# Conformer and MoE layer in float32: the attention part written out period by period, with the next chunk's value and gate tiles inside the steps

## Chip, core and metric

One core of a Trainium2 chip. The metric is the device time of one execution, in microseconds (us). TensorE is named PE, VectorE DVE, ScalarE ACT, GpSimd POOL and the DMA queue's engine SP.

## What is computed

One encoder layer on 2048 tokens of width 1024, batch 1. The part that the change touches is everything before the experts:

```python
x = layer_norm(x, ln_in_g, ln_in_b)
proj = x @ w_in[l] + b_in[l]
a, gt = proj[..., :c1], proj[..., c1:c2]
q, k, v = proj[..., c2:c3], proj[..., c3:c4], proj[..., c4:]
conv_out = conformer_conv(a, gt, w_dw[l], ln_conv_g[l], ln_conv_b[l])
attn_out = swa_gqa_sinks(q, k, v, sinks[l])
mix = jnp.concatenate([conv_out, attn_out], axis=-1) @ w_out[l] + b_out[l]
x = layer_norm(ALPHA * x + mix, ln_mix_g[l], ln_mix_b[l])
```

`conformer_conv` is `a * sigmoid(gt)`, a causal depthwise convolution of width 31 over 512 channels, a layer norm over the channels, and silu. `swa_gqa_sinks` is attention of 8 query heads and 2 key heads of 64, in which a chunk of 64 queries sees its own and the previous 64 keys, and each head has a sink in its softmax. Behind it come a router with two levels, two experts of 32 for each token, and a last layer norm.

## The kernel before

The tokens go through in four chunks (NCH) of 512 (T), each of four token tiles of 128. All the matmuls are float32; a projection works on values split into a high and a rest part, as three matmuls for each pair (`project`, L695).

A chunk has these pieces:
- **Front.** SP loads x, DVE normalises a token tile (`ln1`), POOL makes the scaled residual in the one buffer `xb` and SP stores it to DRAM (`res_d`), PE transposes the tile (L677), ACT scales it and makes the high part `xTh`, DVE the rest `xTl` (L1231).
- **Projections.** 14 column tiles of w_in: four gate and four value tiles of the convolution by turns, four q tiles, one k tile, and the v tile, whose matmuls are 128 wide (L717). `projections` runs them as one block. In chunk 0 they are made from raw weights (ACT high, DVE rest) and stored to DRAM (`wi_d`); later chunks load them into a ring of NRING = 5 slots (SP, L408).
- **Convolution.** ACT's sigmoid and DVE's `glu` fill `u`; DVE then runs 124 taps (31 for each of four channel tiles, L1283 and L1286) into `acc`. `TAPS` sets their order: 12 of the first tile alone, then two tiles by turns, and the last 12 of the fourth alone. PE takes the mean over the channels (L797), DVE subtracts it, ACT squares, PE sums the squares (variance, L823), POOL takes the power, DVE and PE spread it (L804), DVE multiplies, and ACT's silu writes `mixc`.
- **Attention.** Eight steps (AS) of 64 queries. In a step PE makes the scores (L731, L733, L735), DVE the maximum (`softmax_max`, L1307 to L1313), ACT four exps (L1048), DVE the division (`softmax_norm`), PE transposes the probabilities (`p_transposes`, L743), ACT copies them, and in the next step PE multiplies them with the values (`attend`, L754).
- **Output.** Eight output halves of 128 tokens x 512 columns (`out_half`, L763), DVE adds the residual (`out_evac`, L1332) in one of two buffers `rt`, a second layer norm (`ln2`), its store, its transposes (L771) and the router's logits (L778).

Each engine runs its instructions in the order in which they are written. `chunk(c, has_out, has_front)` exists once for each engine: the projections of chunk c first, then the eight steps, which hold the output halves, second norms and routers of chunk c - 1 and the front of chunk c + 1. Chunks 1 and 2 are the two turns of a loop on each engine. The output of chunk 3 comes after the last step, outside. In PE's `chunk`:

```python
projections(c)
...
for a in range(AS):
    scores(c, a)
    if a:
        attend(c, a - 1)
```

## Time and profile before

| | |
|---|---|
| median of 3 runs (lowest to highest) | 1997.7 us (1993.77 to 2000.5) |
| the profiled execution | 1996.24 us |
| its span | 1994.5 us |
| PE busy | 1669.9 us (84%) |
| DVE busy | 1313.2 us (66%) |
| ACT busy | 786.0 us (39%) |
| POOL busy | 348.0 us (17%) |
| mean granted clock of PE | 0.909 of full speed |
| a projection tile's load (`ring<-wi_d`, 1 MB), issue to landing | 4.8 us |

Busy time is the time in which an engine executes an instruction, waits not counted; matmuls are pipelined, and their ends are modelled. A releaser is the instruction whose end let a waiting one start.
### The profile page before, as it was taken

What the parts mean: (1) busy time and instruction counts of PE and PEld (TensorE: products, weight loads), DVE (VectorE), ACT (ScalarE), POOL (GpSimd) and SP (SyncE); (2) the same over time, 40 slices, a digit from 0 to 9 for tenths busy, and PEclk for the clock granted to TensorE, in tenths of its full rate; (3) what the DMA queues carried; (4) which work ended last, traced back from release to release, by engine and by line L of the source; (5) the groups of instructions that cost most, each with busy time, mean ns of one, the idle gap of its engine ahead of it and who ended that gap; (6) DMA issues with size and microseconds to landing.
All of it is one profiled execution on the core that took longest, in us unless ns stands there. A gap on an engine that the chain in (4) does not pass through costs nothing.

```text
span 1994.5 us, 23761 instructions
## 1 busy us (share of the span) xinstructions
PE 1669.9 (84%) x7569; PEld 1291.2 (65%) x7570; DVE 1313.2 (66%) x1781; ACT 786.0 (39%) x1367; POOL 348.0 (17%) x333
## 2 busy tenths in 40 slices
PE   1793689787997899798729999999999999999940
PEld 0682478455864578454427888888888887788830
DVE  3599559852987658742377947564665598574947
ACT  2311430233022420221117735553554577463735
POOL 3102200220011200000022212222212121121225
PEclk9995689887998889898868999999999999999975
DMA  6882144123431241025327967996696999687965
GB/s 191 265 278 84 38 163 158 43 95 115 172 127 37 90 172 60 1 84 201 130 81 262 368 203 232 305 303 182 200 314 183 307 377 372 212 284 263 362 204 235
DMA packets 145874, 386.55 MB, mean 194 GB/s; under 512 B 17486, under 2 KB 27887, under 8 KB 138638
## 3 DMA queue, kind: packets, MB, share of 16 engines
q1 hardware_dynamic: 131662, 334.31, 46.2%
q0 software_dynamic: 14144, 51.39, 10.8%
q8 instruction: 36, 0.59, 0.1%
q14 instruction: 32, 0.26, 0.0%
HBM read 312.27 MB, written 73.40 MB: 193 GB/s over the span
## 4 chain that ended last, share of the span: by engine, by line
PE 64%; issue 12%; DVE 9%; DMA 7%; ACT 4%; POOL 3%; SPq 1%; POOLq 0%; DVEq 0%; ACTq 0%
PE bank L695 11%; PE bank L763 8%; PE bank L926 8%; PE bank L928 8%; PE bank L927 8%; DMA arena<-in_w_dram 5%; PE bank L941 4%; PE bank L943 4%; PE bank L942 3%; DVE big L1286 2%; PE bank L778 2%; PE bank L907 2%; PE bank L717 1%; ACT bank L989 1%; DVE rest L1557 1%
## 5 line engine op out<-in xcount | busy, mean ns | idle before, releaser
L1557 DVE TENSOR_TENSOR rest<-arena,high 128x1024 fp32r<-128x1024 f32 x256 | 300.4, 1220 | 57.1 <-ACT high L1128 56.5
L1286 DVE SCALAR_TENSOR_TENSOR big<-big,cols 128x512 f32<-128x512 f32 x480 | 329.6, 747 | 3.4
L926 PE MATMUL bank<-high,xeh 128*128 128x512 f32 x768 | 305.8, 398 | 13.3 <-DVE xel L1549 13.3
L928 PE MATMUL bank<-high,xel 128*128 128x512 f32 x768 | 301.2, 392 | 0.0
L927 PE MATMUL bank<-rest,xeh 128*128 128x512 f32 x768 | 300.8, 392 | 0.0
L1128 ACT CAST high<-arena 128x1024 fp32r<-128x1024 f32 x256 | 253.5, 1051 | 78.8 <-DVE big L1536 37.8
L695 PE MATMUL bank<-xTh,ring 128*128 128x512 f32 x832 | 262.5, 396 | 12.0 <-issue 7.3
L763 PE MATMUL bank<-arena,big 128*128 128x512 f32 x512 | 232.8, 610 | 4.6 <-issue 4.6
L695 PEld LDWEIGHTS bank<-xTh,ring 128*128 128x128 f32 x832 | 159.8, 192 | 47.2 <-issue 9.0
L763 PEld LDWEIGHTS bank<-arena,big 128*128 128x128 f32 x512 | 99.0, 197 | 126.2 <-issue 126.2
L926 PEld LDWEIGHTS bank<-high,xeh 128*128 128x128 f32 x768 | 145.2, 189 | 44.3 <-issue 15.5
L928 PEld LDWEIGHTS bank<-high,xel 128*128 128x128 f32 x768 | 145.2, 189 | 31.4
L695 PE MATMUL bank<-xTl,ring 128*128 128x512 f32 x416 | 164.7, 396 | 0.0
L927 PEld LDWEIGHTS bank<-rest,xeh 128*128 128x128 f32 x768 | 145.5, 189 | 29.4
L941 PE MATMUL bank<-high_w,heh 128*128 128x512 f32 x384 | 154.4, 402 | 3.3 <-DVE rest L1601 3.3
L1601 DVE TENSOR_TENSOR rest<-arena,high_w 128x1024 fp32r<-128x1024 f32 x128 | 148.2, 1219 | 6.1 <-ACT high_w L1171 6.1
L943 PE MATMUL bank<-high_w,hel 128*128 128x512 f32 x384 | 150.6, 392 | 0.0
L942 PE MATMUL bank<-rest,heh 128*128 128x512 f32 x384 | 150.3, 391 | 0.0
L559 POOL TENSOR_TENSOR rs<-ve,mhalf 128x1 f32<-128x1 f32 x32 | 33.2, 1038 | 645.5 <-DVE ve L1222 476.0
L1171 ACT CAST high_w<-arena 128x1024 fp32r<-128x1024 f32 x128 | 124.8, 1055 | 2.5 <-DMA arena<-in_w_dram 2.5
L1575 DVE TENSOR_TENSOR big<-big,bank 128x512 f32<-128x512 f32 x48 | 32.9, 685 | 123.8 <-PE bank L928 123.8
L625 POOL DMA_INDIRECT big<-x_d,idx x50 | 56.5, 1130 | 316.1 <-PE bank L907 306.0
(208 smaller groups left out, 2350.5 us busy)
## 6 DMA issues: line engine op xcount, KB each, us to landing
arena<-in_w_dram SPq DMA_DIRECT2D x96, 2048.0 KB, 14.8
ring<-wi_d SPq DMA_DIRECT2D x42, 1024.0 KB, 4.8
wi_d<-ring SPq DMA_DIRECT2D x14, 1024.0 KB, 6.4
big<-in_x_dram SPq DMA_DIRECT2D x16, 512.0 KB, 4.2
res_d<-big SPq DMA_DIRECT2D x16, 512.0 KB, 3.6
arena<-res_d SPq DMA_DIRECT2D x16, 512.0 KB, 4.3
x_d<-arena SPq DMA_DIRECT2D x16, 512.0 KB, 2.6
sum_d<-arena SPq DMA_DIRECT2D x16, 512.0 KB, 3.6
```

Source lines behind the costliest of these rows:

```text
L695: m = pe.matmul(dst, w[:, a, :], b_[:, k, :], start=(k == 0 and j == 0), stop=(k == KD - 1 and j == 2))
L763: m = pe.matmul(PR[i % 4][:, :], mt[:, k % CT, j * P:(j + 1) * P], wout[:, k, n * 512:(n + 1) * 512], start=(k == 0), stop=(k == KD - 1))
L926: pe.matmul(dst[:, :], xeh[:, k, :], wh13[s][w][:, k, :], start=(k == 0), stop=False)
L927: pe.matmul(dst[:, :], xeh[:, k, :], wl[s][w][:, k, :], start=False, stop=False)
L928: m = pe.matmul(dst[:, :], xel[:, k, :], wh13[s][w][:, k, :], start=False, stop=(k == KD - 1))
L941: pe.matmul(YB[n][:, :], heh[:, f, :], wh2[:, f, c0], start=(f == 0), stop=False)
L942: pe.matmul(YB[n][:, :], heh[:, f, :], wl[s][2][:, f, c0], start=False, stop=False)
L943: m = pe.matmul(YB[n][:, :], hel[:, f, :], wh2[:, f, c0], start=False, stop=(f == KE - 1))
L1128: act.copy(wh13[s][w][:, 2 * q:2 * q + 2, :], we[s][w][:, 2 * q:2 * q + 2, :])\
L1286: m = dve.scalar_tensor_tensor(acc[:, ct, :], u[:, ct, k:k + T], w, acc[:, ct, :], ALU.mult, ALU.add)
L1557: dve.tensor_tensor(wl[s][w][:, k2, :], we[s][w][:, k2, :], f32(wh13[s][w][:, k2, :]), ALU.subtract)\
L1601: dve.tensor_tensor(wl[s][2][:, q, :], we[s][2][:, q, :], f32(wh2[:, q, :]), ALU.subtract)\
```

## The change

The functions `chunk` are gone on all five engines. In their place stand `first_period`, `middle_period(c)` for chunks 1 and 2, and `last_period`, written out, with no loop. A period begins when the chunk's own projections are done; it ends with the projections of the next. What is moved:

- PE: `projections` is split into `gate_tile`, `a_tile`, `q_tile`, `k_tile` and `v_tile`. The gate and value tiles of chunk c + 1 stand inside steps 3 to 7 of chunk c (in middle periods 4 to 7), in the order gate, gate, value, value; q, k and v follow the last step. The output halves of chunk c - 1 stand in steps 0 to 3, two in each, and no longer one in each of seven steps. The mean moves from step 2 to step 4 (middle). `last_period` has the halves 0 to 4 of chunk 3 inside steps 6 and 7 and just behind.
- DVE: the taps of chunk c + 1 begin in step 5 of chunk c; 72 of them are done before the steps of chunk c + 1. The norms of the first two token tiles of chunk c + 2 stand between taps 56 and 72 (in the very first chunk: between 50 and 72).
- ACT: the sigmoids of the next chunk stand in the steps, between exps; silu writes in place.
- Buffers: the ring has 4 slots and not 5; `rt` has 3 and not 2; `mix[c % 2]` is `acc` or `mixc` by turns, for taps, mean, silu and output of chunk c; the squares and `x2T` have a place of their own in the arena (they shared `sg`).
- SP: the tile loads 4 to 13 of chunk c + 1 are issued behind the last store of chunk c - 1's output.

The diff's core:

```diff
-        NRING, NRAW = 5, 4
+        NRING, NRAW = 4, 4
...
+        NRT = 3
+        rt_at = wout_at + KD * D
+        rt = arena[:, rt_at:rt_at + NRT * D].rearrange("p (s n) -> p s n", s=NRT)
+        x2T = arena[:, rt_at + NRT * D:rt_at + (NRT + 1) * D].rearrange("p (k n) -> p k n", n=P)
+        sq2 = arena[:, rt_at + NRT * D:rt_at + (NRT + 1) * D].rearrange("p (s n) -> p s n", s=2)
...
-                if has_out:
-                    pe.wait_ge(S["mixc_ready"], 4 * c)
-                    pe.wait_ge(S["o_ready"], 8 * c)
-                    pe.wait_ge(S["qk_ready"], 5 * (c + 1))
-                    out_half(c - 1, 0)
-                for a in range(AS):
-                    scores(c, a)
-                    if a:
-                        attend(c, a - 1)
-                    if a == 2:
-                        if has_front:
...
+            def period(c):
+                if c == 0:
+                    load_x(1, 0)
+                    load_x(1, 1)
+                else:
+                    for j in range(NRT):
+                        load_res(c - 1, j)
+                store_res(c + 1, 0)
+                load_tile(c + 1, 0)
+                load_tile(c + 1, 1)
+                store_res(c + 1, 1)
+                load_tile(c + 1, 2)
+                load_tile(c + 1, 3)
+                load_x(c + 1, 2)
+                load_x(c + 1, 3)
+                if c:
+                    store_x2(c - 1, 0)
+                store_res(c + 1, 2)
+                if c:
+                    load_res(c - 1, 3)
+                    store_x2(c - 1, 1)
+                store_res(c + 1, 3)
+                if c + 2 < NCH:
+                    load_x(c + 2, 0)
+                    load_x(c + 2, 1)
+                if c:
+                    store_x2(c - 1, 2)
+                    store_x2(c - 1, 3)
+                for n in range(NRING, NW):
+                    load_tile(c + 1, n)
+
...
+                scores(c, 4)
+                pe.wait_ge(S["o_evac"], 8 * (c - 1) + 6)
+                gate_tile(c + 1, 0)
+                attend(c, 3)
+                pe.wait_ge(S["o_evac"], 8 * c)
+                gate_tile(c + 1, 1)
+                pe.wait_ge(S["lg_ready"], 4 * (c - 1) + 1)
+                x2_transposes(c - 1, 1)
+                router(c - 1, 1)
+                pe.wait_ge(S["lg_ready"], 4 * (c - 1) + 2)
+                conv_mean(c)
+                p_transposes(c, 4)
+
+                scores(c, 5)
+                a_tile(c + 1, 0)
+                attend(c, 4)
+                a_tile(c + 1, 1)
+                conv_variance(c)
+                pe.wait_ge(S["cv_sum"], c + 1)
+                x2_transposes(c - 1, 2)
+                router(c - 1, 2)
+                p_transposes(c, 5)
+
+                scores(c, 6)
+                pe.wait_ge(S["u_ready"], 4 * (c + 1) + 1)
+                gate_tile(c + 1, 2)
+                attend(c, 5)
+                pe.wait_ge(S["u_ready"], 4 * (c + 1) + 2)
+                gate_tile(c + 1, 3)
+                conv_broadcast(c)
+                p_transposes(c, 6)
+
+                scores(c, 7)
+                a_tile(c + 1, 2)
+                attend(c, 6)
+                a_tile(c + 1, 3)
+                pe.wait_ge(S["crs_ready"], c + 1)
+                pe.wait_ge(S["lg_ready"], 4 * (c - 1) + 3)
+                x2_transposes(c - 1, 3)
+                router(c - 1, 3)
+                p_transposes(c, 7)
+                q_tile(c + 1, 0)
+                attend(c, 7)
+                for g in range(1, GQ):
+                    q_tile(c + 1, g)
+                k_tile(c + 1)
+                v_tile(c + 1)
...
+                attend(c, 5)
+                pe.wait_ge(S["o_evac"], 8 * (c - 1) + 6)
+                out_half(c, 1)
+                p_transposes(c, 6)
+
+                scores(c, 7)
+                pe.wait_ge(S["o_evac"], 8 * (c - 1) + 7)
+                out_half(c, 2)
+                attend(c, 6)
+                pe.wait_ge(S["o_evac"], 8 * c)
+                out_half(c, 3)
+                p_transposes(c, 7)
+
+                pe.wait_ge(S["o_evac"], 8 * c + 1)
+                out_half(c, 4)
+                attend(c, 7)
+                pe.wait_ge(S["lg_ready"], 4 * c)
+                x2_transposes(c, 0)
+                router(c, 0)
+                pe.wait_ge(S["o_evac"], 8 * c + 2)
+                out_half(c, 5)
+                pe.wait_ge(S["lg_ready"], 4 * c + 1)
+                x2_transposes(c, 1)
+                router(c, 1)
+                pe.wait_ge(S["o_ready"], 8 * NCH)
+                for i in range(6, 8):
+                    pe.wait_ge(S["o_evac"], 8 * c + i - 3)
+                    out_half(c, i)
...
+            def conv_end(c, i0):
+                conv_taps(c, i0, CW * CT)
+                dve.wait_ge(S["conv_st"], CW * CT * (c + 1))
+                if c < NCH - 1:
+                    dve.tensor_copy(u[:, :, 0:HALO], u[:, :, T:T + HALO]).then_inc(S["halo_u"], 1)
 
...
+                softmax_max(c, 4)
+                conv_taps(c, 102, 106)
+                softmax_norm(c, 4)
+                conv_end(c, 106)
+                ln2(c - 1, 3)
+
+                softmax_max(c, 5)
+                conv_centre(c)
+                softmax_norm(c, 5)
+                glu(c + 1, 0)
+                conv_taps(c + 1, 0, 4)
+                glu(c + 1, 1)
+                conv_taps(c + 1, 4, 8)
+                conv_var(c)
+
+                softmax_max(c, 6)
+                conv_taps(c + 1, 8, 12)
+                softmax_norm(c, 6)
+                conv_diag(c)
+                conv_taps(c + 1, 12, 26)
+
+                softmax_max(c, 7)
+                conv_scale(c)
+                softmax_norm(c, 7)
+                glu(c + 1, 2)
+                conv_taps(c + 1, 26, 32)
+                glu(c + 1, 3)
+                conv_taps(c + 1, 32, 56)
+                if c + 2 < NCH:
+                    ln1(c + 2, 0)
+                    ln1(c + 2, 1)
+                conv_taps(c + 1, 56, 72)
+                v_evac(c + 1)
...
+            conv_taps(0, 27, 32)
+            tile_rest(13)
+            conv_taps(0, 32, 50)
+            ln1(1, 0)
+            ln1(1, 1)
+            conv_taps(0, 50, 72)
+            v_evac(0)
```

How the instructions stand. On PE, before, the end of step 0 and step 1 of the loop's chunk: transposes of the probabilities, scores of step 1, at once attend, an output half, transposes, scores of step 2 (the ISA and REGISTER_ALU rows count the loop's semaphores):

```order
L743 MATMUL bank<-ident,big 128x128 x4
L731 MATMUL bank<-big 128x128 x4
L754 MATMUL bank<-big 64x256 x2
L763 MATMUL bank<-arena,big 128x512 x8
L739 REGISTER_ALU
L743 MATMUL bank<-ident,big 128x128 x4
L733 MATMUL bank<-big 128x64
L735 MATMUL bank<-big 128x64
```

Now, behind the second gate tile in step 4 of chunk 1 (its last matmul is the first row): transposes and router of the output before, the convolution's mean, transposes of the probabilities, scores of step 5, and the first value tile begins. The second piece is the end of that tile, attend, and the start of the second value tile.

```order
L725 MATMUL bank<-xTh,ring_50 128x512
L804 MATMUL bank<-ident,arena 128x128 x8
L811 MATMUL bank<-wr,arena 128x36 x8
L817 MATMUL bank<-big,cmean 128x512 x4
L776 MATMUL bank<-ident,big 128x128 x4
L764 MATMUL bank<-big 128x128 x4
L725 MATMUL bank<-xTh,ring_51 128x512
L725 MATMUL bank<-xTl,ring_51 128x512
```

```order
L725 MATMUL bank<-xTl,ring_51 128x512
L725 MATMUL bank<-xTh,ring_51 128x512
L787 MATMUL bank<-big 64x256 x2
L725 MATMUL bank<-xTh,ring_52 128x512
L725 MATMUL bank<-xTl,ring_52 128x512
```

What moved: a tile of 24 matmuls stands between scores and attend, and the mean stands in front of the transposes that the step's softmax needs.

On DVE, before, step 1 of chunk 0: 4 taps under the exps, the division, the last 12 taps, the copy of u's edge, and a first layer norm begins:

```order
L1286 SCALAR_TENSOR_TENSOR big<-big,cols 128x512 x4
L1319 TENSOR_TENSOR den<-psum_,es 128x4
L1321 RECIPROCAL rden<-den 128x4
L1323 TENSOR_TENSOR big<-big,rden 128x512
L1286 SCALAR_TENSOR_TENSOR big<-big,cols 128x512 x12
L1374 COPY big<-big 128x4x30
L1212 BN_STATS bst<-big 128x6 x2
L1214 BN_AGGR mv<-bst 128x2
L1222 TENSOR_SCALAR ve<-mv 128x1
L1224 TENSOR_SCALAR big<-big,mv,rs 128x1024
```

Now, step 4 of chunk 1: 4 taps, the division, the last 18 taps, the copy, a second layer norm, and the maximum of step 5:

```order
L1684 SCALAR_TENSOR_TENSOR big<-big,cols 128x512 x4
L1723 TENSOR_TENSOR den<-psum_,es 128x4
L1725 RECIPROCAL rden<-den 128x4
L1727 TENSOR_TENSOR big<-big,rden 128x512
L1684 SCALAR_TENSOR_TENSOR big<-big,cols 128x512 x18
L1692 COPY big<-big 128x4x30
L1610 BN_STATS bst<-arena 128x6 x2
L1612 BN_AGGR mv<-bst 128x2
L1644 TENSOR_SCALAR ve<-mv 128x1
L1645 SCALAR_TENSOR_TENSOR arena<-arena,mv,big 128x1024
L1649 SCALAR_TENSOR_TENSOR arena<-arena,rs,big 128x1024
L1711 TENSOR_REDUCE mx<-bank 128x4
```

What moved: the last taps stand one softmax before the mean as they did, but in step 4 and 18 of them; the norm follows them.

## Rows read from the trace of the kernel before

**Rows 1.** Windows by v tile: length; busy PE, PEld, DVE, ACT, POOL; PEclk, DMA, GB/s.
```profile
63.70:147.30 83.60, 83.27 (x409) 70.63 (x409) 70.01 (x100) 16.61 (x20) 4.76 (x2) 1.00 0.81 250
147.30:345.00 197.70, 137.67 (x637) 111.19 (x637) 144.71 (x237) 52.18 (x152) 21.98 (x13) 0.76 0.31 111
345.00:570.70 225.70, 196.60 (x867) 141.12 (x867) 153.87 (x259) 57.33 (x164) 28.09 (x17) 0.89 0.31 112
570.70:789.20 218.50, 195.42 (x868) 139.13 (x867) 153.70 (x259) 57.32 (x164) 28.09 (x17) 0.91 0.27 97
789.20:990.60 201.40, 174.65 (x651) 98.92 (x650) 88.38 (x165) 38.76 (x125) 13.61 (x11) 0.89 0.24 90
```

**Rows 2.** Windows on the attention steps of chunks 1, 2 and 0.
```profile
351.00:487.30 136.30, 107.21 (x445) 67.71 (x443) 83.95 (x153) 50.46 (x154) 27.18 (x16) 0.83 0.22 79
...
577.00:706.00 129.00, 105.92 (x445) 65.84 (x443) 83.80 (x153) 45.38 (x149) 26.89 (x16) 0.85 0.21 75
...
149.00:261.30 112.30, 52.93 (x219) 39.34 (x219) 77.54 (x136) 38.37 (x133) 21.98 (x13) 0.59 0.20 77
```

**Rows 3.** Chain of waits, chunk 1's projections: start us, us, what.
```profile
261.27 73.05 PE bank L695 x312
334.32 10.67 PE bank L717 x96
```

**Rows 4.** Timeline of PE in chunk 2's steps: start us, us, instruction.
```profile
577.46 0.33 PE L733 MATMUL bank<-big 128*128 128x64 f32 x2
...
579.19 7.09 PE L763 MATMUL bank<-arena,big 128*128 128x512 f32 x16
586.12 1.04 PE L677 MATMUL bank<-ident,big 128*128 128x128 f32 x8
586.99 0.60 PE L743 MATMUL bank<-ident,big 128*128 128x128 f32 x4
587.42 1.06 PE L731 MATMUL bank<-big 128*128 128x128 f32 x8
591.48 0.65 PE L754 MATMUL bank<-big 128*64 128x256 f32 x4 [3.00 <-ACT big L1071]
...
609.43 5.91 PE L797 MATMUL bank<-big,cmean 128*128 128x512 f32 x8 [6.35 <-DVE big L1286]
...
622.04 3.67 PE L823 MATMUL bank<-cmean,big 128*128 128x1 f32 x32
...
644.84 1.98 PE L778 MATMUL bank<-wr,big 128*128 128x36 f32 x16 [0.73 <-ACT big L1008]
```

**Rows 5.** Waits of PE from 261 to 706 us: in total, times, longest.
```profile
PE bank L754 <- ACT big L1071: 22.6, 10, 3.0
...
PE bank L797 <- DVE big L1286: 12.7, 2, 6.4
```

**Rows 6.** Chain of waits at the loop's jump back.
```profile
480.35 6.96 issue
```

**Rows 7.** Timeline of ACT, chunk 3's first exp.
```profile
798.00 1.28 ACT L1048 ACT_TABLE_LOAD   x1 [17.97 <-issue]
799.30 0.37 ACT L1048 ACTIVATE big<-bank,negm 128x128 f32<-128x128 f32 x1
```

**Rows 8.** Timeline: DVE's taps, and DVE beside POOL.
```profile
165.78 9.36 DVE L1286 SCALAR_TENSOR_TENSOR big<-big,cols 128x512 f32<-128x512 f32 x14
...
374.26 9.41 DVE L1286 SCALAR_TENSOR_TENSOR big<-big,cols 128x512 f32<-128x512 f32 x12
...
649.86 2.34 POOL L566 TENSOR_TENSOR big<-big 128x1024 f32<-128x1024 f32 x1 [8.46 <-DMA res_d<-big]
...
649.97 2.24 DVE L1312 TENSOR_TENSOR sk<-sink_b,mm_ 128x4 f32<-128x4 f32 x1
```

**Rows 9.** DMA queue of SP: the issue of chunk 1's x, and landing.
```profile
128.70 1.41 SPq L362 DMA_DIRECT2D big<-in_x_dram  x2
...
big<-in_x_dram SPq DMA_DIRECT2D x2, 512.0 KB, 16.5
```

1021 lines of the change are left out of this document (678 added, 343 removed).

## Prediction

> **What bounds the kernel now.** I read the page first: TensorE is the busiest engine, 84% of the span in the table above. Then I cut the part before the experts into stretches, by the ends of the four value-projection tiles (the v tile, the last of each chunk): the busy time and the granted clock of each [rows 1]. The first stretch, chunk 0's projections, is full: PE busy 83.3 of 83.6 us at full clock. The other four are not. The two middle ones last 225.7 and 218.5 us, PE is busy 196.6 and 195.4 of them, and the clock is 0.89 and 0.91. Cut once more [rows 2], the loss lies in the eight attention steps of each chunk: clock 0.83 and 0.85 there, and 0.59 in chunk 0's steps, where nothing but the steps' own small matmuls stands and PE is busy 53 of 112 us. The experts begin after 990.6 us and their instructions are the same in both kernels.
>
> How much work PE really has, I take from rows at full clock (starts to starts). 13 projection tiles take 73.05 us, 5.6 each, and the v tile 10.7 [rows 3]. An output half takes 6.93 (579.19 to 586.12), the eight transposes of a token tile 0.87, the four of the probabilities 0.43, the scores of an even step 1.73, of an odd one 1.06, attention times values 0.65 [rows 4]. The router of a token tile takes 1.98 and the convolution's variance 3.67; its mean is half as many matmuls of an output half's shape, 3.5, its broadcast 0.9 [rows 4]. A middle stretch is then 73.0 + 10.7 + 8 x 6.93 + (4 x 1.73 + 4 x 1.06) + 8 x (0.65 + 0.43) + 4 x 0.87 + 4 x 0.87 + 4 x 1.98 + 3.5 + 3.7 + 0.9 = 182 us. **Both middle stretches hold 182 us of PE work and last 226 and 218.** The rest is waiting, 29 and 23 us by [rows 1], and matmuls at half clock after waits, about 14. The waits themselves, over both stretches [rows 5]: 22.6 us where attention times values stands straight behind the scores and waits for the probabilities' copy (3.0 each, [rows 4]), 12.7 where the mean waits for the last taps, 7.3 at the loop's jump back, which [rows 6] shows too.
>
> **The change, part by part.** *Work.* The count of matmuls, taps, copies and bytes is unchanged. Only ScalarE's table loads grow: before 13 run up to the end of attention, now 23 by the order. Ten more at 1.28 us are 12.8 us on an engine busy 57 of 225 us [rows 1]; the exp follows its load at once (798.00 + 1.28, then 799.30, [rows 7]), so I take 0.5 us a load where exp waits for it and hide the rest. The Trainium skill (ScalarE: Activation LUTs, "What ACT_TABLE_LOAD costs") has 1.28 us and a drain of 1.38 besides, 2.66 a switch; by that a middle stretch would be some 3 us longer and the total about 9 worse. The row here shows no gap behind the load, so the sum doesn't use it.
>
> *Middle stretches.* Four gate and four value tiles of the next chunk (45 us) leave the solid block and go between scores and probability transposes; after the last step stand only four q tiles, k and v (39 us). I walked PE and VectorE through one period with the prices above. PE's work between scores(a) and scores(a+1) is 11, 17, 18, 18, 20, 20, 15 and 16 us for a = 0 to 7. The softmax chain fits: in [rows 4] the scores end at 579.19 and the transposes start at 586.99 without a wait, so with a half's evacuation in it it takes at most 7.8. Attention times values now has a tile or a half ahead of it in most steps, so its 3 us waits go. VectorE has 154 us of work [rows 1] in 182, and I find it late in three places. The mean of step 4 stands behind the last 18 taps, six at 0.67 and twelve at 0.78 (9.41 for 12, [rows 8]): PE gets there 2 us early. In step 5 the chain variance, sum, transposes, router costs 1.5. Step 1's transposes wait 0.5 for a layer norm, and four routers wait 0.7 each for a copy. That is 7 us of waits; 7 more I give to half clock and to the shared slowdown described next: 182 + 14 = **196**, against 225.7 and 218.5: -29.7 and -22.5. 7 of the first are the jump back, gone with the loop.
>
> *VectorE beside POOL.* Two of the small softmax instructions take 2.24 instead of 0.16 us while POOL multiplies or adds a residual, itself 2.34 [rows 8]. The four residuals of a period stay, so this stays too; in the middle stretches most fall where VectorE has slack.
>
> *First stretch (147.3 to 345).* Here PE has only 114 us of work and VectorE decides. VectorE is less far with the taps of chunk 0 when PE ends its v tile (50 against about 86), because the layer norms of chunk 1's first two token tiles now stand ahead of them, and their x is loaded behind w_out: before, issued at 128.7 and landing 16.5 us later [rows 9]. With the four-slot ring the last store comes some 3 us later, so x lands near 144, VectorE waits about 10 us, and softmax 0 begins near 167, some 9 later than now. VectorE's busy time from 147.3 on: 144.7 before [rows 1], plus some 14 taps (10) and two more layer norms (5, an estimate: each passes twice over 1024 columns, and a tap's 512 take 0.67, [rows 8]): 160. To it I add 18 of waiting: 6 where the next scores stand behind the mean, 6 for the two first value tiles, 6 for exps. 178 against 197.7: **-20**. Ends: 168 with hardly a wait, 197 with none of the cover working.
>
> *Last stretch.* 162 us of PE work in 201.4. The last chunk's output halves 0 to 3 move into steps 6 and 7, but PE now reaches the mean of step 2 15 us before the taps are done (52 taps and two layer norms stand ahead on VectorE), waits 3 for silu and about 8 in the final layer norms and routers. 162 + 26 + 6 of half clock = 194: **-7**. Ends: 180 and 201.
>
> *Chunk 0's projections.* A ring of four slots leaves three tiles, 16.8 us, from a slot's release to its next use, and a tile's cast, subtraction and store must fit. DMA is 81% busy there [rows 1]. I take +2; ends 0 and +12. Later periods have three tiles too, but a tile load lands in about 5 us (the table above); the queue holds tiles 4 to 13 behind the stores of x2, which by my walk ends at 88 us of 196, 20 before tile 4 is used. No wait.
>
> *Sum.* -29.7 - 22.5 - 19.7 - 7.4 + 2 = -77 us. The profiled execution took 1996.2 (span 1994.5): **1919 us**; the median of the runs shown is 1997.7, 1.5 above it, which I leave aside.
>
> **Rivals.** A measurement of this kernel can tell 0.3%, 6 us, from no change.
> 1. *The waits only move* (0.17). Each step has a new neighbour to wait for, and a middle stretch keeps 37 us of waits and half clock: 182 + 37 = 219, as now with the loop's 7 us gone. -7 + 0 - 20 - 7 + 2 = -32: about 1965. For it: my walk uses durations without the small gaps between engines. Against it: the largest wait [rows 5] has one plain cause that the order removes.
> 2. *VectorE becomes the bound* (0.09). 154 us of work, 8 to 10 of slowdown beside POOL and 40 of waiting for PE in order: 205 per middle stretch, 188 in the first, no gain in the last: -21 - 14 - 10 + 2 = -43, 1953.
> 3. *The clock stays low in the steps: slower* (0.06). 143 us of a middle period's 182 now stand in the steps. At the 0.59 of chunk 0's steps [rows 2] they take 242, plus 39 and 7 of waits 288: about +62 and +70, and with the first stretch unchanged some 2120. It decides from a clock of 0.81 in the steps, where 143 / 0.81 + 39 + 7 = 222, today's mean. That is near the 0.83 and 0.85 seen; but there PE waited 3 us in every second step, in chunk 0 for most of the time. The Trainium skill (TensorE: Matmul & The Clock Gate, Part 1) says that the throttled state is the default and activity releases it; rows 1 and 2 agree, and filling the steps then raises the clock.
> 4. *It doesn't do what it says* (0.03). The order shows the tiles in the steps, but should VectorE or a load hold PE at the first of them in each period, all 45 us stay a block: about 1990 to 2000.
>
> **How the numbers follow.** The forecast's own case has 0.65: 1885 (the waits as walked, hardly any half clock, the first and last stretch near their low ends) to 1955. The range 1885 to 1965 adds rival 2 and half of rival 1, and leaves out the rest. Faster by over 0.3%: 0.65 + 0.17 + 0.09 = 0.91, less 0.01 for a rival 1 that eats all; within 0.3%: 0.04; slower: 0.06.
>
> **What would show it.** Between the ends of v tiles 1, 2 and 3: 190 to 200 us each, granted clock at or above 0.95, VectorE's busy time unchanged near 154. The wait of attention times values for the copy, 22.6 us over two stretches, should be under 6. A wait of 1 to 4 us of the mean for taps in the middle periods, about 15 in the last. The first softmax at 165 to 170 us. The last router's end near 915 instead of 990. After it 1004 us as now. I am wrong if a middle stretch lasts over 210 us, or if the time after the last router changes by over 5.

## The result, and the profile after

| | |
|---|---|
| changed kernel, median of 4 runs (lowest to highest) | 1964.4 us (1961.0 to 1965.4) |
| kernel before, beside it, median of 4 | 1999.1 us (1993.8 to 2002.5) |
| ratio, with its 95% interval | 0.983 (0.982 to 0.985) |
| its profiled execution: time, span | 1963.8 us, 1962.1 us |
| PE, DVE, ACT, POOL busy | 1659.6, 1329.7, 798.5, 351.0 us |
| mean granted clock of PE | 0.917 |

The change gains 35 us where 77 were forecast. The same windows as [rows 1], cut at the ends of the v tiles in the trace of the changed kernel (length; busy PE, PEld, DVE, ACT, POOL; PEclk, DMA, GB/s):

```profile
63.40:147.20 83.80, 83.80 (x410) 71.02 (x411) 48.71 (x65) 17.18 (x21) 4.79 (x2) 1.00 0.80 243
147.20:340.70 193.50, 126.64 (x635) 102.11 (x635) 160.72 (x251) 56.34 (x155) 35.09 (x19) 0.78 0.31 114
340.70:545.00 204.30, 193.77 (x867) 137.47 (x867) 169.17 (x270) 61.85 (x167) 30.65 (x18) 0.92 0.33 124
545.00:746.20 201.20, 189.06 (x867) 134.62 (x867) 149.16 (x249) 61.85 (x167) 18.71 (x11) 0.94 0.31 113
746.20:958.30 212.10, 184.49 (x651) 106.81 (x649) 102.59 (x186) 39.76 (x123) 13.47 (x11) 0.85 0.22 82
```

Against [rows 1] and against the forecast:

| stretch | before | forecast | after | PE idle | PE busy over its counted work |
|---|---|---|---|---|---|
| chunk 0's projections | 83.6 | 85.6 | 83.8 | 0 | |
| first | 197.7 | 178 | 193.5 | 66.9 | |
| second | 225.7 | 196 | 204.3 | 10.5 | 11.8 |
| third | 218.5 | 196 | 201.2 | 12.1 | 7.1 |
| last | 201.4 | 194 | 212.1 | 27.6 | 22.5 |

The last column is busy time less the 182 (middle) or 162 us (last) of work that the forecast counted at full clock: about what half clock costs. After the last router come 1003.8 us, as before. So the miss lies in three places: 15.5 us in the first stretch, 13.5 in the middle ones, and 18 in the last, which is even longer than before. The kernel before had such a surplus too: 14.6 and 13.4 us in its middle stretches and 12.7 in its last (174.65 busy in [rows 1] for 162 counted).

**The middle stretches** did what was forecast in kind. TensorE's waits from 256 to 701 us, the window of [rows 5] moved along:

```profile
PE bank L817 <- DVE big L1684: 9.8, 2, 5.7
PE bank L707 <- DVE xTl L1629: 4.9, 2, 2.5
PE bank L811 <- ACT arena L1235: 3.9, 5, 0.9
PE bank L707 <- DVE big L1622: 2.7, 2, 1.4
```

Attention times values (L787), which waited 22.6 us in [rows 5], is no longer among the rows with over 1 us. No run puts the tiles back behind the steps; that the new order took these waits away is read from the rows. The windows of the attention steps, as in [rows 2]:

```profile
351.00:475.00 124.00, 114.25 (x466) 74.26 (x465) 97.46 (x163) 41.77 (x130) 18.74 (x11) 0.90 0.27 99
558.00:685.00 127.00, 115.64 (x486) 76.59 (x485) 101.84 (x170) 40.43 (x120) 18.71 (x11) 0.91 0.23 85
```

The clock there is 0.90 and 0.91 against 0.83 and 0.85. Where it is not 1.0 is seen in slices of 10 us of the third stretch:

```profile
636.00:646.00 10.00, 4.27 (x12) 2.25 (x12) 9.12 (x15) 0.19 (x1) 1.48 (x1) 0.59 0.00 0
646.00:656.00 10.00, 10.00 (x45) 6.99 (x43) 5.83 (x13) 4.51 (x13) 0.04 (x1) 0.90 0.78 301
656.00:666.00 10.00, 9.80 (x60) 8.45 (x56) 7.13 (x11) 1.64 (x3) 0.00 (x0) 0.96 0.61 221
666.00:676.00 10.00, 9.25 (x43) 8.86 (x43) 0.18 (x2) 1.95 (x4) 1.02 (x1) 0.50 0.01 5
```

The first slice holds the mean's wait. In the last one TensorE is busy 9.25 of 10 us, and still at 1.2 GHz. The timeline of PE shows what stands there:

```profile
661.88 3.92 PE L826 MATMUL bank<-cmean,arena 128*128 128x1 f32 x32
666.07 1.97 PE L804 MATMUL bank<-ident,arena 128*128 128x128 f32 x8 [0.27 <-DVE cve L1746]
668.71 3.63 PE L811 MATMUL bank<-wr,arena 128*128 128x36 f32 x16 [0.68 <-ACT arena L1235]
672.15 1.09 PE L776 MATMUL bank<-ident,big 128*128 128x128 f32 x4
```

The router takes 3.63 us where it took 1.98 [rows 4]. Variance, transposes, router, probability transposes and the small scores stand in one row; in the kernel before a broadcast and an output half stood between variance and router. That half ran slow there too, 8.61 us for 6.93, but the router behind it did not.

**The first stretch**: VectorE's timeline around the v tile of chunk 0, and POOL's.

```profile
123.00 12.01 DVE L1684 SCALAR_TENSOR_TENSOR big<-big,cols 128x512 f32<-128x512 f32 x18
147.12 1.29 DVE L1610 BATCH_NORM_STATS2 bst<-big 128x6 f32<-128x512 f32 x2 [12.12 <-DMA big<-in_x_dram]
...
152.85 2.82 DVE L1622 TENSOR_SCALAR big<-big,mv,rs 128x1024 f32<-128x1024 f32 x1 [0.66 <-POOL rs L580]
155.59 2.82 DVE L1684 SCALAR_TENSOR_TENSOR big<-big,cols 128x512 f32<-128x512 f32 x1
...
158.73 17.50 DVE L1684 SCALAR_TENSOR_TENSOR big<-big,cols 128x512 f32<-128x512 f32 x20
```

```profile
152.78 2.34 POOL L587 TENSOR_TENSOR big<-big 128x1024 f32<-128x1024 f32 x1
155.20 2.67 POOL L589 TENSOR_TENSOR big<-big 128x1024 f32<-128x1024 f32 x1
160.93 2.73 POOL L587 TENSOR_TENSOR big<-big 128x1024 f32<-128x1024 f32 x1 [3.07 <-DMA res_d<-big]
163.73 2.67 POOL L589 TENSOR_TENSOR big<-big 128x1024 f32<-128x1024 f32 x1
```

The x of chunk 1 lands at 147.1, 3 us later than forecast, and VectorE has idled 12.1. Behind it POOL's residual works beside the taps. A pass that takes 0.81 us alone and a tap that takes 0.7 each take 2.82; twenty taps take 17.5 us (13.3 in a_all below, where POOL does no residual). Softmax 0 begins at 178.5, where 165 to 170 were forecast. That is 31.4 us behind x's landing; the forecast had 23 (144 to 167), and with the residual cut short (a_short_residual below) it is 23.1 (148.6 to 171.7).

**The last stretch**: TensorE's waits of over 1 us from 746 to 960 us.

```profile
PE bank L817 <- DVE big L1684: 13.4, 1, 13.4
PE bank L811 <- ACT arena L1235: 8.9, 8, 2.3
PE bank L804 <- DVE arena L1649: 2.1, 1, 2.1
PE bank L796 <- ACT big L1301: 1.6, 1, 1.6
```

The mean waits 13.4 us for taps and silu holds half 0 for 1.6: these are the forecast's 15 and about half of its 3. Half clock is another matter. From the variance's end on (832 us; the mean ended at 820) TensorE is nearly always busy and yet slow: a router takes 3.63 us, an output half 8.61 instead of 6.93.

```profile
828.68 3.78 PE L826 MATMUL bank<-cmean,arena 128*128 128x1 f32 x32
...
835.37 3.63 PE L811 MATMUL bank<-wr,arena 128*128 128x36 f32 x16 [0.67 <-ACT arena L1235]
...
843.00 8.61 PE L796 MATMUL bank<-arena,big 128*128 128x512 f32 x16
```

The windows from the end of the variance into that half, in the changed kernel and in a_taps_spread below, whose mean does not wait, are alike:

```profile
832.00:846.00 14.00, 13.06 (x53) 11.03 (x53) 2.03 (x7) 3.51 (x13) 1.01 (x1) 0.51 0.34 114
```

```profile
813.00:827.00 14.00, 13.06 (x57) 11.89 (x57) 1.82 (x8) 2.05 (x6) 1.02 (x1) 0.51 0.35 114
```

So this half clock does not come from the mean's wait.

### The profile page after: what moved, and what is told of

Same layout as the page of the kernel before. It is cut to its first block, busy times and chain, and to the rows that moved or that the text cites. A ratio compares the mean times of both kernels' runs of the same rounds, so it can differ in the third digit from the quotient of the medians.

```text
span 1962.1 us, 23063 instructions
## 1 busy us (share of the span) xinstructions
PE 1659.6 (85%) x7569; PEld 1282.4 (65%) x7570; DVE 1329.7 (68%) x1780; ACT 798.5 (41%) x1374; POOL 351.0 (18%) x333
## 3 DMA queue, kind: packets, MB, share of 16 engines
q0 software_dynamic: 14144, 51.39, 10.9%
## 4 chain that ended last, share of the span: by engine, by line
PE 65%; DVE 16%; DMA 7%; issue 5%; POOL 3%; ACT 3%; SPq 1%; POOLq 0%; DVEq 0%; ACTq 0%
PE bank L725 12%; PE bank L1153 8%; DVE big L1684 8%; PE bank L1155 8%; PE bank L1154 8%; PE bank L796 6%; DMA arena<-in_w_dram 5%; PE bank L1170 4%; PE bank L1168 4%; PE bank L1169 4%; PE bank L1134 2%; PE bank L750 2%; PE bank L811 1%; PE bank L817 1%; POOL rs L580 1%
## 5 line engine op out<-in xcount | busy, mean ns | idle before, releaser
L1684 DVE SCALAR_TENSOR_TENSOR big<-big,cols 128x512 f32<-128x512 f32 x480 | 358.9, 803 | 3.2
L1153 PE MATMUL bank<-high,xeh 128*128 128x512 f32 x768 | 305.4, 398 | 13.8 <-DVE xel L2111 13.8
L725 PE MATMUL bank<-xTh,ring 128*128 128x512 f32 x832 | 271.9, 402 | 5.1 <-DVE xTl L1629 5.1
L2137 DVE TENSOR_TENSOR big<-big,bank 128x512 f32<-128x512 f32 x48 | 32.8, 684 | 123.5 <-PE bank L1155 123.5
L656 POOL DMA_INDIRECT big<-x_d,idx x50 | 51.2, 1024 | 320.8 <-PE bank L1134 314.5
```

The source lines that it names most:

```text
L725: m = pe.matmul(dst, w[:, a, :], b_[:, k, :], start=(k == 0 and j == 0), stop=(k == KD - 1 and j == 2))
L1153: pe.matmul(dst[:, :], xeh[:, k, :], wh13[s][w][:, k, :], start=(k == 0), stop=False)
L1684: m = dve.scalar_tensor_tensor(mix[c % 2][:, ct, :], u[:, ct, k:k + T], w, mix[c % 2][:, ct, :], ALU.mult, ALU.add)
```

## The experiments

Each kernel's stretches (first, second, third, last), from the same cut at the v tiles, and its ratio to the kernel before. Two traces of equal code differ in a stretch by up to 4 us, so a difference of less is told by the ratio or not at all.

| kernel | first | second | third | last | ratio (95% interval) |
|---|---|---|---|---|---|
| before | 197.7 | 225.7 | 218.5 | 201.4 | 1 |
| changed | 193.5 | 204.3 | 201.2 | 212.1 | 0.983 (0.982 to 0.985) |
| a_x_early | 182.6 | 202.1 | 201.3 | 212.2 | 0.978 (0.976 to 0.980) |
| a_taps_early | 194.1 | 204.1 | 201.3 | 206.1 | 0.979 (0.977 to 0.981) |
| a_taps_spread | 193.1 | 204.1 | 201.2 | 196.3 | 0.975 (0.973 to 0.977) |
| a_short_residual | 180.3 | 197.3 | 198.5 | 209.1 | not comparable |
| b_short_residual | 182.1 | 224.2 | 221.9 | 201.3 | not comparable |
| a_dve_residual | 187.2 | 200.5 | 197.8 | 212.1 | 0.978 (0.975 to 0.980) |
| a_split | 196.0 | 201.3 | 201.2 | 209.3 | 0.980 (0.977 to 0.982) |
| a_mean_early | 193.7 | 200.8 | 201.5 | 209.5 | 0.983 (0.980 to 0.987) |
| a_halves_out | 194.4 | 204.2 | 201.3 | 219.7 | 0.987 (0.984 to 0.990) |
| b_unrolled | 197.7 | 222.3 | 215.3 | 201.3 | 0.998 (0.996 to 0.999) |
| a_all | 179.8 | 194.9 | 194.8 | 195.9 | 0.960 (0.958 to 0.963) |
| a_chain | 175.9 | 197.8 | 194.7 | 195.6 | 0.959 (0.956 to 0.961) |
| a_no_split | 175.9 | 197.6 | 197.7 | 196.4 | 0.963 (0.961 to 0.965) |
| a_mean_late | 175.8 | 191.1 | 191.1 | 197.6 | 0.953 (0.951 to 0.954) |

**x loaded earlier** (a_x_early). SyncE, ahead of w_out's loads:

```diff
+            load_x(1, 0)
+            load_x(1, 1)
             for i in range(NRING):
                 sp.wait_ge(tile_out[i], 16 * ((NW - 1 - i) // NRING + 1))
...
             def period(c):
-                if c == 0:
-                    load_x(1, 0)
-                    load_x(1, 1)
-                else:
+                if c:
```

> The changed kernel with one thing moved: the loads of chunk 1's first two token tiles are issued ahead of w_out's loads instead of behind them. In the changed kernel VectorE waits 12.1 us for the first of them (landing at 147.1), and then 12 us of taps stand ahead of its v evacuation. Theory A (VectorE decides the first stretch, and the late x is part of it): the 12.1 us wait goes, the stretch from v tile 0 to v tile 1 falls from 193.7 to 182 to 184 us, the whole by 9 to 12, about 1953. Theory B (the waits only move: TensorE's waits in chunk 0's steps have other causes, so VectorE's 12 us turn up as a wait elsewhere): the stretch keeps over 190 and the whole falls by less than 3.

In its timeline the first layer norm of chunk 1 starts right behind the taps, without the 12.1 us:

```profile
122.49 12.01 DVE L1683 SCALAR_TENSOR_TENSOR big<-big,cols 128x512 f32<-128x512 f32 x18
134.42 1.27 DVE L1609 BATCH_NORM_STATS2 bst<-big 128x6 f32<-128x512 f32 x2
```

The first stretch is 182.6, 10.9 shorter, and the last router ends 13.6 us earlier. Theory A holds: VectorE's order decides there. The wait itself lies ahead of the stretch; what it costs is the work that it pushes into it (VectorE is busy 150.3 us there instead of 160.7).

**The last chunk's taps** (a_taps_early, a_taps_spread). VectorE idles 15.7 us for the v tile of chunk 3; the first edit puts 18 taps there, the second also spreads the other 22:

```diff
                 conv_taps(c + 1, 56, 72)
+                if c == NCH - 2:
+                    conv_taps(c + 1, 72, 90)
                 v_evac(c + 1)
```

```diff
                 softmax_norm(c, 0)
+                conv_taps(c, 90, 96)
                 out_evac(c - 1, 1)
-                conv_taps(c, 72, 90)
+                conv_taps(c, 96, 105)
                 out_evac(c - 1, 2)
...
-                conv_taps(c, 90, 106)
+                conv_end(c, 105)
                 out_evac(c - 1, 4)
```

> The changed kernel with 18 taps of the last chunk (72 to 89) moved on VectorE from behind its first softmax to ahead of the evacuation of its v tile, where VectorE idles 15.7 us waiting for that tile. Theory A (the last stretch is a chain: taps, mean, variance, broadcast, scaling, silu, the chunk's own output halves): the mean's wait of 13.4 us falls to 0 to 2, the stretch from 212 to 199 to 202, the whole by 10 to 13, about 1952. Theory B (silu is late for other reasons, the small matmuls at half clock and the routers' copies): half 0 of the last chunk begins at most 3 us earlier, and the whole gains under 4.

> As the kernel with 18 taps of the last chunk ahead of its v evacuation, and the 22 taps left spread over the waits that VectorE then had: six and nine between the evacuations of output halves 0, 1 and 2 in step 0, the last seven in step 1. There the moved taps had only moved VectorE's idle time: it waited 2.8 and 6.2 us for halves 1 and 2 ahead of the next taps, and the mean still waited 11.2. Theory A (the order on VectorE is at fault): VectorE ends its taps before TensorE asks for the mean, the mean's wait falls under 1, the last stretch is 198 to 202 instead of 212, the whole 10 to 13 below the changed kernel. Theory B (the small matmuls at half clock and the chain behind the mean set silu's end): the mean comes 13 earlier, but half 0 of the last chunk at most 5.

The first gave 6 us, between its theories: the mean still waited 11.2. The timeline of VectorE in a_taps_early shows the idle time moved, not gone:

```profile
761.35 0.69 DVE L1736 TENSOR_TENSOR arena<-bank,arena 128x512 f32<-128x512 f32 x1 [2.79 <-PE bank L796]
768.22 0.69 DVE L1736 TENSOR_TENSOR arena<-bank,arena 128x512 f32<-128x512 f32 x1 [6.18 <-PE bank L796]
```

With taps in these two holes the mean waits 0.3 and the stretch is 196.3, 15.8 shorter, a little more than theory A asked: 13.5 less idle and 2.3 less busy time at half clock. Of the single edits that leave nothing out this one gives the most, and it is one of order on VectorE. It is not a part of the miss: the forecast of 194 had these 15 us of waiting in it. The 20 us of half clock that stay are.

**POOL's residual** (a_short_residual, b_short_residual, a_dve_residual). Two kernels shorten it, one from the changed kernel and one from the kernel before; the third moves it to VectorE:

```diff
-                pool.tensor_tensor(xb[:, :], xt[:, j % 2, :], ag_b[:, :], ALU.mult).then_inc(S["xb_st"], 1)
+                w = D if n < TT else 32
+                pool.tensor_tensor(xb[:, 0:w], xt[:, j % 2, 0:w], ag_b[:, 0:w], ALU.mult).then_inc(S["xb_st"], 1)
```

```diff
                 conv_taps(c + 1, 32, 56)
                 if c + 2 < NCH:
                     ln1(c + 2, 0)
+                    residual(c + 2, 0)
                     ln1(c + 2, 1)
                 conv_taps(c + 1, 56, 72)
+                if c + 2 < NCH:
+                    residual(c + 2, 1)
...
```

> The changed kernel with POOL's residual of chunks 1 to 3 made on 32 of its 1024 columns; the rest of the residual is left out (so the routing differs, and only the time up to the last router is read). Theory A (VectorE's instructions are held up while POOL multiplies and adds, and VectorE decides the first stretch): its taps go from 359 us to about 330 (803 to 735 ns each), no run of taps is stretched any more (17.5 us for 20 becomes 13.5), the first stretch falls from 193.7 by 12 to 15, the middle ones by 2 to 5 each, the last by nothing. Theory B (VectorE has room for it): taps get shorter but the first stretch falls by under 4 and the middle ones by under 1.

> The kernel before with POOL's residual of chunks 1 to 3 made on 32 of its 1024 columns; the rest of the residual is left out (the routing differs, so the time up to the last router is read). The same edit took 26.7 us off the changed kernel up to its last router (958.3 to 931.6) and 48 off VectorE's busy time. Theory A (the cost beside POOL became due with the change: before, the residuals fell on small softmax instructions and on VectorE's 30 us of idle time in each stretch): the last router ends 3 to 12 us earlier than 990.4. Theory B (it is the same in both kernels and has no part in the forecast's miss): 22 to 30 us earlier.

> The changed kernel with the residual's multiplication and addition of chunks 1 to 3 made by VectorE itself behind each layer norm, instead of by POOL beside it. By L1649 a pass over 1024 columns takes VectorE 1.28 us, so it gets 12 x 2.56 = 31 us more work of its own. Theory A (while POOL does a residual, VectorE stands still for nearly all of its 4.7 us; shortening the residuals took 48 us off VectorE's busy time): VectorE's busy time up to the last router falls from 630 by 12 to 20, and the last router ends 5 to 15 us earlier (943 to 953 instead of 958). Theory B (only some of POOL's time holds VectorE up, so that 31 us of own work cost more): busy time the same or up, last router at 958 or later, up to 970.

With POOL's residual cut to 32 columns, the changed kernel's last router ends at 931.6 instead of 958.3, 26.7 earlier: 13.2 in the first stretch, 7.0 and 2.7 in the middle ones, 3 in the last (2.7 and 3 are less than equal code differs by). The taps and the first stretch are as theory A had them, the second gains more than its 5. TensorE's waits show where this comes from: the mean waits 2.9 and 3.2 and no longer 4.0 and 5.7, and the front's transposes, which waited 2.5 in each middle stretch for VectorE's rest part (L707 <- DVE xTl above), no longer wait for it. In the kernel before the same edit gave 13.8, and neither theory fits as it was put: 15.6 in the first stretch, and nothing in the middle ones together (-1.5 and +3.4, both less than equal code differs by). The rows of the taps, from the groups of VectorE, in the kernel before, its short-residual version, the changed kernel and a_dve_residual:

```profile
L1286 DVE SCALAR_TENSOR_TENSOR big<-big,cols 128x512 f32<-128x512 f32 x480 | 329.6, 747 | 3.4
```

```profile
L1287 DVE SCALAR_TENSOR_TENSOR big<-big,cols 128x512 f32<-128x512 f32 x480 | 329.6, 747 | 3.4
```

```profile
L1684 DVE SCALAR_TENSOR_TENSOR big<-big,cols 128x512 f32<-128x512 f32 x480 | 358.9, 803 | 3.2
```

```profile
L1687 DVE SCALAR_TENSOR_TENSOR big<-big,cols 128x512 f32<-128x512 f32 x480 | 330.8, 747 | 3.2
```

Before, no tap was ever held up; the change put taps behind the layer norms, into the time of POOL's residual, and there they lose 28 us, all of it on 14 taps of up to 2.9 us. The layer norms' passes lose most of the rest (L1622: 12 take 21.9 us, and 9.8 with the residual cut short). VectorE's busy time up to the last router is 630 us in the changed kernel, 582 with short residuals (48 less), and 610 with the residual on VectorE itself, although that gives it 29 us of work (24 passes of 1.22). That version is 13.4 us faster up to the last router, as its theory A had it. The Trainium skill (SBUF — State Buffer, "Who interferes with whom") says that a VectorE instruction with two SBUF inputs and a GpSimd instruction that reads SBUF exclude each other, and the one that came first holds the port pair for its whole length. The rows above agree: POOL's pass from 155.20 to 157.87, and a tap that starts at 155.59 and ends at 158.41.

**The row of small matmuls** (a_split, a_no_split). In both middle periods the third router moves behind the next gate tile:

```diff
                 conv_variance(c)
-                pe.wait_ge(S["cv_sum"], c + 1)
-                x2_transposes(c - 1, 2)
-                router(c - 1, 2)
                 p_transposes(c, 5)
...
                 gate_tile(c + 1, 2)
+                pe.wait_ge(S["cv_sum"], c + 1)
+                x2_transposes(c - 1, 2)
+                router(c - 1, 2)
                 attend(c, 5)
```

> The changed kernel with the transposes and the router of the previous chunk's third token tile moved, in both middle periods, from right behind the variance to behind the next gate tile, so that variance, transposes, router, probability transposes and scores no longer stand in one row of some 14 us. Theory A (TensorE's clock falls there, 0.51 in that slice, although TensorE is hardly idle, because only such small matmuls stand together; in chunk 0's period, where the variance has a tile soon behind it, it stays at full speed): the granted clock between variance and gate tile stays at 1.0, and each middle stretch is 4 to 7 us shorter, the whole 8 to 12, about 1954. Theory B (the clock falls from the mean's wait or at any variance, wherever the router stands): the clock falls as before and the whole stays within 3 us.

> As the kernel with the four edits, but with the third router of the middle periods left behind the variance, as in the changed kernel. Theory A (the row of small matmuls costs TensorE half clock for some 10 us): the granted clock behind the variance falls to 0.5 to 0.6 in a slice of 10 us again, each middle stretch is 198 to 201 instead of 194.9, the whole 6 to 12 above the kernel with the four edits. Theory B (moving it alone gave nothing, and the residual on VectorE explains the middle stretches): each within 2 of 194.9, the whole within 4.

Alone it changed the middle stretches by -3.0 and 0, and the last one, which it does not touch, by 2.8: inconclusive. Taken out of a_all, both grow, by 2.7 and 2.9, less than theory A's 3 to 6 and more than theory B's 2 allow. The second of a_chain below, with a_all's code there, is 197.8 as well, so the first of these two says nothing; the intervals of the ratios 0.963 and 0.960 overlap. The clock behind the variance, in a_no_split and then in a_all:

```profile
640.00:650.00 10.00, 9.83 (x41) 9.40 (x42) 1.86 (x6) 1.65 (x8) 0.00 (x0) 0.50 0.00 0
```

```profile
640.00:650.00 10.00, 10.00 (x43) 8.85 (x42) 5.94 (x13) 2.19 (x10) 1.02 (x1) 0.72 0.00 0
```

The half clock behind the variance is longer with the router in the row; that this costs 3 us a period fits, but is not shown. And moving the router ends only part of it: variance, probability transposes and scores alone still go with a low clock. In a_mean_late below, where TensorE waits for nothing in that slice and only variance, probability transposes, scores and the start of a gate tile stand there, it reads:

```profile
620.00:630.00 10.00, 10.00 (x53) 9.52 (x53) 6.20 (x14) 2.74 (x8) 1.02 (x1) 0.61 0.59 248
```

**The mean's wait in the middle periods** (a_mean_early, a_mean_late). The first moves a layer norm of VectorE behind the taps, the second, upon a_all, the mean itself:

```diff
                 softmax_max(c, 3)
-                ln2(c - 1, 2)
                 softmax_norm(c, 3)
...
                 conv_end(c, 106)
+                ln2(c - 1, 2)
                 ln2(c - 1, 3)
```

```diff
-                pe.wait_ge(S["lg_ready"], 4 * (c - 1) + 2)
-                conv_mean(c)
                 p_transposes(c, 4)

                 scores(c, 5)
                 a_tile(c + 1, 0)
+                pe.wait_ge(S["lg_ready"], 4 * (c - 1) + 2)
+                conv_mean(c)
                 attend(c, 4)
```

> The changed kernel with the second layer norm of the third token tile moved, in both middle periods, from step 3 to behind the last taps, so that VectorE ends its taps some 5.8 us earlier and TensorE's mean need not wait (4.0 and 5.7 us in the changed kernel, with a granted clock of 0.82 and 0.64 in that slice and 0.84 and 0.85 in the next). Theory A (the middle stretches lie over the forecast because such a wait costs its own length and then as much again at half clock): the mean's waits fall under 1, the slices around it keep 1.0, the two stretches are together 14 to 20 us shorter. Theory B (the half clock there has other causes, the small matmuls behind the variance among them): together 6 to 10, no more than the waits themselves.

> As the kernel with the four edits, with the mean of both middle periods moved on TensorE from the end of step 4 to behind the first value tile of step 5, so that the taps have 7 us more. Theory A (the mean's wait of 3.7 and 4.0 us costs its length and as much again at half clock): the wait goes, the slices around it keep 1.0, each middle stretch falls from 194.9 by 5 to 8. Theory B (the wait turns up again at the variance, which now follows the mean by one tile only, or the half clock stays with the variance's row): each falls by under 3 or grows.

The first missed its aim: the mean still waits 3.2 in both, and the two stretches are together 3.2 us shorter, less than either theory has. The third stays at 201.5: the wait fell by 2.5 and TensorE's busy time rose by 2.8, at half clock. The second ends the wait; the windows of its two middle stretches:

```profile
321.70:512.80 191.10, 186.52 (x867) 133.34 (x867) 158.26 (x271) 61.66 (x167) 9.30 (x9) 0.96 0.35 133
512.80:703.90 191.10, 186.54 (x867) 133.33 (x867) 157.20 (x272) 61.64 (x167) 8.20 (x7) 0.96 0.32 119
```

191.1 against 194.9 and 194.8: 3.8 and 3.7, the wait's length and no more, between the theories. The clock stays at 0.96. Both runs speak against a wait that costs its length again in half clock.

**The output halves inside** (a_halves_out): PE's last steps with the halves behind them again.

```diff
                 scores(c, 6)
-                pe.wait_ge(S["mixc_ready"], 4 * NCH)
-                pe.wait_ge(S["o_evac"], 8 * (c - 1) + 5)
-                out_half(c, 0)
                 attend(c, 5)
-                pe.wait_ge(S["o_evac"], 8 * (c - 1) + 6)
-                out_half(c, 1)
                 p_transposes(c, 6)
...
+                pe.wait_ge(S["mixc_ready"], 4 * NCH)
+                pe.wait_ge(S["o_evac"], 8 * (c - 1) + 5)
+                out_half(c, 0)
                 attend(c, 7)
+                for i in range(1, 5):
+                    pe.wait_ge(S["o_evac"], 8 * (c - 1) + i + 5)
+                    out_half(c, i)
```

> The changed kernel with one part undone: the last chunk's output halves 0 to 4 stand behind its last attention step again instead of between its steps 6 and 7 and behind them (the two evacuations and the layer norm with them). Theory A (the halves fill TensorE's waits for the softmax of steps 6 and 7): those two steps leave TensorE idle or at half clock, the last stretch grows from 212 by 8 to 14. Theory B (silu's end holds half 0 in either place and the steps run beside it): it changes by under 3.

The last stretch grows by 7.6, just under theory A's 8. The timeline of PE shows what the halves had covered:

```profile
881.18 1.11 PE L776 MATMUL bank<-ident,big 128*128 128x128 f32 x4 [4.67 <-DVE big L1722]
...
888.10 0.92 PE L776 MATMUL bank<-ident,big 128*128 128x128 f32 x4 [3.04 <-DVE big L1722]
```

**The loop alone** (b_unrolled): `with ...Fori(1, NCH - 1) as c` becomes `for c in range(1, NCH - 1)` on all five engines.

> The kernel before with its loop over chunks 1 and 2 written out (the same instructions in the same order). Theory A (the forecast's: the loop costs only TensorE's 7 us at the jump back, within the stretch from v tile 1 to v tile 2): that stretch falls from 225.7 to 217 to 219, the others stay within 1, the whole is 6 to 8 below before. Theory B (the jump is covered, or waits on registers hold other engines up as well): either under 3, or both middle stretches fall by over 5 each.

The wait of 7.3 us is gone, and the two middle stretches fall by 3.4 and 3.2, which fits neither theory: in the second TensorE's busy time rises from 196.6 to 202.9, at clock 0.88. Up to the last router it is 6.8 us, by the ratio 0.1 to 0.4%. So the forecast's 7 fits the whole; for its place these differences, each less than equal code shows, decide nothing.

**All together** (a_all, a_chain). a_all is the sum of a_x_early, a_taps_spread, a_split and a_dve_residual. a_chain also frees the convolution's chain in the last period from the attention steps:

```diff
+                conv_broadcast(c)
                 out_half(c - 1, 7)
                 attend(c, 3)
-                conv_broadcast(c)
...
                 scores(c, 5)
+                pe.wait_ge(S["mixc_ready"], 4 * NCH)
+                pe.wait_ge(S["o_evac"], 8 * (c - 1) + 5)
+                out_half(c, 0)
```

> Four of the edits together: x of chunk 1 loaded ahead of w_out, the last chunk's taps ahead of its v evacuation and spread, the third router of a middle period behind the next gate tile, the residual on VectorE. Alone they took 10.9 off the first stretch, 15.8 off the last, 3 off the middle ones, and 6.3, 3.8 and 3.3 off the first three. Theory A (they remove different losses, so that their gains add up, less where two meet in the first stretch): the last router ends 36 to 44 us earlier than 958.3, the whole is 1918 to 1928, 0.962 to 0.967 of the kernel before. Theory B (with VectorE relieved another engine's waits decide): under 28, the whole over 1936.

> As the kernel with the four edits, and the chain behind the last chunk's mean freed from its attention steps: the diagonal straight behind the variance, the broadcast ahead of output half 7, the scaling in step 4, silu ahead of the exps of step 5, and the last chunk's output halves 0 to 4 from step 5 on, one step earlier. Theory A (the last stretch is still held by this chain: 62.7 us from the mean to half 0, with 12 of waits and about half of the time at 0.65 to 0.75 of the clock): half 0 begins 12 to 16 us after the start of step 5's scores instead of in step 6, the last stretch is 5 to 10 shorter than with the four edits alone. Theory B (the last stretch is TensorE's own work and the final routers): within 3.

a_all ends its last router at 912.8, 45.5 us earlier than the changed kernel; alone the four gave 13.5, 17.9, 13.4 and 4.7, together 49.5. They remove different losses, as theory A had it, and a little more than its 36 to 44. The whole is 1918.8 us. In a_chain half 0 begins 12 us earlier in the last stretch, and the last stretch stays as it is, 195.6: once the mean no longer waits, that chain holds nobody, as theory B had it.

The fastest kernel here is a_mean_late: 1905.1 us, 0.953 of the kernel before. In the two short-residual kernels the routing differs and with it the experts' time, so their whole time says nothing.

## Why the forecast missed

The sign was right, and so was the cause in kind. The size was not: 1964.4 us lies above the forecast's own case (1885 to 1955), at the far edge of its range, and the gain is less than half of the one forecast. Three terms of the sum were too small: the "6 of half clock" in the last stretch (22.5 measured), the "18 of waiting" in the first (32.8), and the 14 for waits, half clock and slowdown in a middle one (22.3 and 19.2). Of its signs, the vanished wait of attention times values, the mean's 13.4 in the last stretch and the 1004 us behind the last router came. The middle stretches are over its 190 to 200, the clock in them is 0.92 and 0.94 and not 0.95, VectorE is busy 169 and 149 us and not 154 in each, and softmax 0 and the last router are late (178.5 and 958.3).

- **Work and sign.** TensorE's counted work held: a_mean_late's middle stretches are busy 186.5 us at clock 0.96, for 182 counted. The wait of attention times values went, and so did the one at the jump back. The experts' 1004 us stayed, and so did chunk 0's projections (forecast +2, measured 0).
- **Table loads.** ScalarE's groups show 23 up to the end of attention in the kernel after and 13 before, so ten more, as forecast. In its timeline an exp still follows its load by 0.02 us (650.38 + 1.28, then 651.68), with no drain of 1.38 behind it, and in the middle stretches the transposes of the probabilities, which need the exps, wait for nothing by over 1 us. That the loads cost nothing was not tried by itself.
- **"VectorE beside POOL: stays, in the middle stretches mostly slack."** This step failed. It priced the slowdown by where the residuals fell before: on small softmax instructions and idle time. The change moved taps there; VectorE lost 48 us instead of 28, and the time lost is 26.7 instead of 13.8. It is 7 and 2.7 us of the middle stretches' 8.3 and 5.2 over the forecast, for which the sum had a share of 7, and the kernel before shows nothing of it in its middle stretches. In the first stretch it cost 13.2 us, but 15.6 before as well: that was already in the 144.7 from which the forecast started, so it is no part of the miss there, although it did delay softmax 0.
- **The first stretch, 178 forecast, 193.5 measured.** VectorE's busy time was forecast at 160 and is 160.7, in part by luck: 17 us of hold-ups are in it, 3.4 more than before, and by the two kernels with short residuals (143.9 and 131.3) the moved work came to 12.6 and not 15. The 18 us of waiting were 32.8. Scores cost 13.3 where 6 were forecast, 8.1 of them at once, behind chunk 0's mean (255.6 us); the value tiles 6.2 and ScalarE's copies of chunk 1's transposes 5.9, where 6 and 6 (for exps) were forecast; POOL's powers for the layer norms 4.0, which the sum did not have; small gaps the rest. Softmax 0 came 11 us late: 3 by x, 8 by the residual beside layer norms and taps.
- **"14 of waits and half clock" in a middle stretch.** These were 22.3 and 19.2: 10.5 and 12.1 of waits for 7, and 11.8 and 7.1 of half clock for the 7 that it shared with the slowdown. The mean waited 4.0 and 5.7 for the 2 of the walk. The front's transposes waited 3.9 for 0.5, 2.5 of that through POOL's residual. Variance and routers waited less than forecast. Part of the half clock belongs to the row of small matmuls, a place that the forecast does not name.
- **The last stretch, 194 forecast, 212.1 measured.** Waits were 27.6 for 26 forecast, right. The term for half clock was 6 and is 22.5, and this is the largest single part of the miss. The prediction gives no working for the 6, and its own rows speak against it: busy time over counted work was already 12.7 before. The mean's wait is not its source, for without it a_taps_spread still has 20.2. That it came to 22.5 and not 12.7 is not explained by any run; the windows above show it where variance, transposes, router and small scores stand together. And the 15 us of the mean's wait, foreseen, were not necessary, as a_taps_spread shows.
- **The rivals.** Rival 1 named 1965, and the measured time stands there, but not its mechanism: it had middle stretches of 219 and a last one of 194. Rival 2's middle stretches (205: VectorE busy 162 to 164, waiting 40) come close to 204.3 with VectorE busy 169 and idle 35, less to 201.2 with 149 and 52. But with VectorE busy 23 us less (a_short_residual) the second stretch is only 7 shorter, so VectorE bounds it in part at most, and the last stretch, which it left as it was, grew by 10.7. Rival 3 is out: the steps' clock rose to 0.90. So is rival 4: the tiles run in the steps.
- Open is how much of the last stretch's half clock (20 us still in a_taps_spread) could be had by order alone, and what separates the first stretch's 175.8 from 179.8 in kernels of equal code up to there.

## What to carry over

Before moving work on VectorE, look at what POOL does in the place it moves to, not only at what it did beside the instructions that stood there. An engine's idle time ahead of an instruction it must do in order is the place for independent work, but fill the next such hole too, or the idle time only moves. And give half clock a term of its own, sized from the rows: TensorE's busy time less its counted work. Here it was nearly as large as the waits in the last stretch, and it did not go with them: 13.5 us less waiting gave back 2.3 of it, 3.7 less gave nothing.

## What the runs showed of the hardware

- VectorE and POOL: a residual of two passes (2.34 and 2.67 us) held VectorE up for 4.0 us on average (48 us over twelve), while the same two passes on VectorE take 2.45. Here work given to POOL cost VectorE more than doing it. In the kernel before, where the passes fell on small instructions and idle time, it was 2.3 us (28 over twelve), about as much.
- TensorE's clock was at 1.2 GHz (0.50 in a slice) with TensorE busy 9.25 to 9.8 of 10 us, in a row of variance, transposes, router and small scores, and partly so (0.61) with TensorE busy for all of the slice and no router in the row. In chunk 0's period, where only four transposes and an odd step's scores (1.06 us) stand between variance and tile, it stayed at full speed (1.00 from 262 to 302 us). What decides it is not settled.
- Equal code ran up to 4 us apart in one stretch of about 180 us, with TensorE's busy time differing by as much (129.8 and 126.2). What sets it is not settled.
